# Differential attention: a unit's exponentials issued in the same turn as its scores

### What does this kernel compute?

```python
def _differential_attention(q1, q2, k1, k2, v, lam):
    ...
    for start in range(0, s_len, blk):
        end = start + blk
        ...
        mask = kpos[None, :] <= qpos[:, None]
        z1 = jnp.einsum('bhqd,bhkd->bhqk', q1[:, :, start:end], k1[:, :, :end]).astype(jnp.float32) * scale
        z2 = jnp.einsum('bhqd,bhkd->bhqk', q2[:, :, start:end], k2[:, :, :end]).astype(jnp.float32) * scale
        p1 = jax.nn.softmax(jnp.where(mask, z1, -jnp.inf), axis=-1)
        p2 = jax.nn.softmax(jnp.where(mask, z2, -jnp.inf), axis=-1)
        w = p1 - lam * p2
        outs.append(jnp.einsum('bhqk,bhkd->bhqd', w.astype(v.dtype), v[:, :, :end]))
    return jnp.concatenate(outs, axis=2)
```

### Which lines change?

ScalarE's program of the differential groups is reordered. Before, the exponentials of unit u + 2 were put on a list in the turn in which their scores are made, and issued in the turn after, behind that turn's copy of w_t and the copy of an output. After, they are issued in the same turn, ahead of the projection halves that `halves_around` calls late. With this kernel's sizes its early list is empty in every turn: the last matmul of each half comes after the point where the scores are made. So each copy or swap of a half now stands behind the exponentials of that turn. TensorE's, VectorE's and GpSimd's programs are the same as before.

```diff
+    def scored_at(self, k):
+
+        before = self.until[k - 1] if k else self.head
+        alone = (self.batches[k][0], 1) not in self.batches
+        return before + (self.until[k] - before) * 2 // 3 if alone and not self.sb else before
+
+    def halves_around(self, k):
+
+        at = self.halves_at(k)
+        return [i for i in at if 24 * (i + 1) <= self.scored_at(k)], [i for i in at if 24 * (i + 1) > self.scored_at(k)]
...
-                            before = G.until[k - 1] if k else G.head
-                            fill_to(before + (G.until[k] - before) * 2 // 3)
+                            fill_to(G.scored_at(k))
...
-                def project_done(k):
-                    for i in ([0] if k < 0 else G.halves_at(k)):
-                        t, h = i // 2, i % 2
...
+                def project_half(i):
+                    t, h = i // 2, i % 2
...
-                project_done(-1)
-                scored = []
+                project_half(0)
                 for k, (u, b) in enumerate(G.batches):
...
-                    else:
-
-                        while scored:
-                            exponentials(*scored.pop(0))
-                        if u + 2 < G.nunits:
-                            scored += [(u + 2, 0)] * (b == 0) + [(u + 2, 1)] * last_b
+                    early, late = G.halves_around(k)
+                    for i in early:
+                        project_half(i)
+                    if not G.sb and u + 2 < G.nunits:
+                        if b == 0:
+                            exponentials(u + 2, 0)
+                        if last_b:
+                            exponentials(u + 2, 1)
                     if G.last and 8 <= k < 11:
                         square(k - 8)
                     if stack_part(G, k) is not None:
                         stacks(g + 1, G.rope, stack_part(G, k))
-                    project_done(k)
+                    for i in late:
+                        project_half(i)
```

More of the change, by code:

```diff
@@ new lines, in project_half, with free @@
+                def project_half(i):
+                    t, h = i // 2, i % 2
+                    if G.is_rope(t):
+                        act.wait_ge(pj_done, G.tile(t) * 2 + (h + 1))
+                        if not (isinstance(g, int) and g == SB_GROUPS - 1 and i == 0):
+                            act.wait_ge(rp_done, G.roped(t, h))
+                        for qd in range(4):
+                            mm = act.activation(swap[32 * qd:32 * qd + 32, :],
+                                                p_proj[32 * (qd ^ 1):32 * (qd ^ 1) + 32, h, :], ACT.Copy)
+                        mm.then_inc(rp_swap, 1)
+                    else:
+                        def free():
+                            if G.last and t == 2:
+                                act.wait_ge(s_gst, 16 * 10)
+                            elif t == 2:
+                                act.wait_ge(tr_done, G.tr(2))
+                            else:
+                                act.wait_ge(st_act, g * 4 + 4)
+                                act.wait_ge(st_dve, g * 4 + 4)
+                                act.wait_ge(st_pool, g * 2 + 2)
+                        if t >= 3:
+                            gate_half(t, h)
+                        else:
+                            plain(G.tile(t), h, gst[0] if G.last and t == 2 else stage[t], free)
```

### What does the profiler show before the change?

The page is one execution under the profiler, slowest core; times in us unless marked ns, Lnnn a source line. Parts: engine busy times, 40 slices in busy tenths (PEclk is TensorE's granted clock), DMA queues, the critical chain, the costliest instruction groups (busy, mean ns, idle before and its releaser), DMA issues. The chain is left out here.

```text
span 1516.9 us, 19312 instructions
## 1 busy us (share of the span) xinstructions
PE 1475.1 (97%) x7152; PEld 1226.8 (81%) x7152; DVE 1007.9 (66%) x1232; ACT 666.8 (44%) x1035; POOL 328.2 (22%) x212
## 2 busy tenths in 40 slices
PE   8999999999999998999999999999999999999997
PEld 7788888887887787888787877888888888888886
DVE  3677877779866556553346688766665467668767
ACT  3455554546556555443021344444444344433343
POOL 2535444446432223210130140000000000000004
PEclk9999999999999999998999999999999999999999
DMA  5101112111110000110452233644442677935553
GB/s 177 56 29 57 56 43 70 55 55 56 43 57 28 29 14 28 39 48 12 136 183 107 89 110 116 217 153 153 153 153 97 215 275 256 325 137 194 194 196 137
DMA packets 111503, 172.40 MB, mean 114 GB/s; under 512 B 6080, under 2 KB 71616, under 8 KB 111296
## 3 DMA queue, kind: packets, MB, share of 16 engines
q1 hardware_dynamic: 111424, 171.33, 33.2%
HBM read 127.27 MB, written 44.04 MB: 113 GB/s over the span
## 5 line engine op out<-in xcount | busy, mean ns | idle before, releaser
L756 PE MATMUL p_proj<-xt_h,w_hi 128*128 128x512 f32 x640 | 254.6, 398 | 0.2 <-DVE xt_l L1589 0.2
L760 PE MATMUL p_proj<-xt_h,w_lo 128*128 128x512 f32 x640 | 253.5, 396 | 0.0
L758 PE MATMUL p_proj<-xt_l,w_hi 128*128 128x512 f32 x640 | 252.1, 394 | 0.0
L2265 POOL TENSOR_TENSOR w_lo<-w_raw,w_hi 128x1024 fp32r<-128x1024 f32 x48 | 120.4, 2508 | 240.2 <-DVE w_hi L1596 239.7
L760 PEld LDWEIGHTS p_proj<-xt_h,w_lo 128*128 128x128 f32 x640 | 120.8, 189 | 23.6
L756 PEld LDWEIGHTS p_proj<-xt_h,w_hi 128*128 128x128 f32 x640 | 120.8, 189 | 22.4 <-DVE xt_l L1589 0.6
L758 PEld LDWEIGHTS p_proj<-xt_l,w_hi 128*128 128x128 f32 x640 | 120.9, 189 | 20.7
L2378 POOL TENSOR_TENSOR row_odd<-row_odd,gains 128x1024 f32<-128x1024 f32 x4 | 10.4, 2622 | 580.7 <-ACT row_odd L1561 580.7
L1589 DVE TENSOR_TENSOR d_al<-f_a,d_ah 128x1024 fp32r<-128x1024 f32 x56 | 68.5, 1224 | 79.5 <-ACT d_ah L1479 79.5
L1479 ACT ACTIVATE d_ah<-f_a 128x1024 fp32r<-128x1024 f32 x56 | 59.2, 1057 | 134.0 <-PE p_av L1130 54.9
L1328 ACT ACTIVATE a_t<-p_tr 128x384 fp32r<-128x384 f32 (+3 forms) x96 | 47.2, 491 | 123.4 <-PE p_tr L858 123.3
(11 more groups left out here) (287 smaller groups left out, 3537.1 us busy)
## 6 DMA issues: line engine op xcount, KB each, us to landing
f_a<-h_terms SPq DMA_DIRECT2D x56, 512.0 KB, 3.4
w_raw<-w_in SPq DMA_DIRECT2D x40, 512.0 KB, 3.9
h_terms<-c SPq DMA_DIRECT2D x40, 512.0 KB, 3.2
f_b<-w_ff SPq DMA_DIRECT2D x40, 512.0 KB, 4.9
r<-w_ff SPq DMA_DIRECT2D x32, 512.0 KB, 4.0
gate_rows<-gst SPq DMA_DIRECT2D x12, 512.0 KB, 5.0
y<-x SPq DMA_DIRECT2D x8, 512.0 KB, 7.8
wo_raw<-w_out SPq DMA_DIRECT2D x8, 512.0 KB, 8.8
```

What stands on the lines that cost most here:

```text
L756: pe.matmul(o, w_hi[n_slot][:, k, :], xt_h[:, k, cols], start=(k == 0), stop=False)
L758: pe.matmul(o, w_hi[n_slot][:, k, :], xt_l[:, k, cols], start=False, stop=False)
L760: mm = pe.matmul(o, w_lo[n_slot][:, k, :], xt_h[:, k, cols], start=False, stop=(k == KT - 1))
L2265: pool.tensor_tensor(w_lo[slot][:, :, :], w_raw[:, :, :], w_hi[slot][:, :, :].bitcast(F32), ALU.subtract).then_inc(wt_lo, 1)
```

### How fast was the old version?

| | |
|---|---|
| median of 3 runs | 1520.76 us (1519.68 to 1521.26) |
| profiled execution, its time / span | 1519.07 us / 1516.9 us |
| granted TensorE clock, mean | 0.994 |
| PE busy | 1475.1 us (97%) |
| DVE busy | 1007.9 us (66%) |
| ACT busy | 666.8 us (44%) |
| POOL busy | 328.2 us (22%) |

### What was predicted before the run?

It took TensorE, 97% busy, to bound the kernel. Three rope groups at +2.0 us each, +6.0, and the last group at -2.8 made +3.2 us: 1524.0 us, between 1514.0 and 1530.0; slower by over 0.2% had 0.41.

### What happened to the run time?

The kernel now needs 0.63% more time.

The changed kernel takes 1531.02 us (median of 4 runs, 1527.17 to 1531.55) against 1520.9 us before: ratio 1.0063, 95% interval 1.005 to 1.0075, slower by 10.1 us. The forecast was 1524.0 us with a range up to 1530.0. The profiled executions are 1530.79 us (span 1528.8) and 1519.07 us (span 1516.9), 11.9 us of span apart.

What follows compares the result with a forecast made beforehand.

Steps and rivals of the forecast that it cites:

- The main cause: Rope groups: swap copies behind two exponentials come about 2.2 us later in turn 2, delaying VectorE's combination and TensorE's transposes.
- Score waits: Differential groups: 7.0 us of TensorE's score waits for exponentials over four groups mostly go, about 1.7 us a group.
- a rope group was priced at +2.0 us: Each of three rope groups: new waits less score waits and a little slack, +2.0 us each, +6.0 together.
- new waits of 4.2 us less 2.2 us: Each rope group: new waits of about 1.8 + 1.7 + 0.7 us, less score waits and a little slack, 2.2 us.
- a wait of 1.8 us: Unit 4's combination slides from 524.27 to about 526.2; TensorE wants to transpose at 524.4, having waited 0.5 us before.
- 0.7 for the late copies of turn 0: Turn 0 of each rope group: the same delay by late swap copies, but less, 0.7 us of new wait.
- 1.7 behind the copies of turn 5: Turn 5 of each rope group: half 3's swap holds up peaks and a combination TensorE already awaits; 1.7 us new wait.
- -2.8 us to group 7: Last group, without rope: gains its score waits and some of its transposes' waits, -2.8 us.
- The other side: VectorE, 66% busy, swallows late rope work; 7 of 13.4 us of waits go, 1514 us; faster by over 0.2% given 0.28.

### Why the direction was right and the size was not

The prediction said: no work is added, TensorE bounds the kernel, earlier exponentials remove the time that TensorE's score matmuls wait for a bank, but in the three rope groups (4 to 6, where projection halves are rotated) ScalarE's swap copies of these halves now stand behind the exponentials and delay VectorE's combination, for which TensorE's transposes wait. It forecast 1524.0 us, +3.2. The kernel took 1531.02, +10.1 us (+12.0 in the four groups of the profiled executions).

**The main cause is what it named.** In turns 0, 2 and 5 of the three rope groups ScalarE does the exponentials, which wait for VectorE's row peaks, ahead of the swap copies. The copies come late and VectorE waits for them (3.42 us at turn 2 of the second rope group). Its rope product and sum stand ahead of the combination, so the combination and the transposes are late too: TensorE waited 19.2 us for combinations instead of 6.4. With only the order of the copies and the exponentials exchanged, both still in the same turn, the kernel took 1512.53 us, 18.5 us less. With the exponentials early only in the turns without a copy of a half it took 1511.68 us. The order inside a turn therefore decides the sign: with the swap copies out of the way the kernel is 8 to 9 us faster than before, and with them behind the exponentials 10 us slower. Of the 8 to 9 us, the profiled executions show 5.3 and 6.7 in the four differential groups; about 2 us lie behind them, and their cause is open. No run kept the copies late and moved VectorE's rope work behind the combination instead; what that would give is not shown.

**Score waits, right.** It took back about 1.7 us of them a group; they fell from 9.6 to 0.9 us over the four groups, 2.2 a group.

**The step that failed: a rope group was priced at +2.0 us, and it cost 4.3, 3.8 and 5.3.** The +2.0 was new waits of 4.2 us less 2.2 us, with nothing for TensorE's clock. Two things were wrong in it.

First, the waits alone cost more. With eight matmuls put into each of the two longest waits of a rope group, the clock stayed at 1.00 in the first and the third of these groups, and they took 65.9 and 66.2 us against 62.4 and 62.8 before: 3.5 and 3.4 us more at the same clock. The added matmuls did not make the groups longer: each time they had ended when the combination did, within 0.1 us, or TensorE still waited up to 0.27 us for it behind them.

Second, PE's busy time grew as well, by 1.6, 1.4 and 2.9 us, for the same matmuls. This is TensorE's clock, granted at 0.97, 0.95 and 0.95 in the three groups against 1.00, 0.97 and 1.00 before. From the timeline behind a wait of 2.04 us in the second rope group of the changed kernel, matmuls of one form, a pair before the clock came back and a pair after:

```profile
520.22 0.63 PE L771 MATMUL p_proj<-xt_h,w_lo 128*128 128x512 f32 x1
520.65 0.63 PE L767 MATMUL p_proj<-xt_h,w_hi 128*128 128x512 f32 x1
...
524.66 0.39 PE L767 MATMUL p_proj<-xt_h,w_hi 128*128 128x512 f32 x1
524.89 0.39 PE L769 MATMUL p_proj<-xt_l,w_hi 128*128 128x512 f32 x1
```

They start 0.43 us apart and then 0.23: 1.2 and 2.4 GHz. Eight such matmuls lie behind that wait, about 1.6 us. In the run with the filled waits the three rope groups together shrank from 202.8 to 199.8 us, 3.0 of the 5.9 us that busy time had grown. The rest reappeared as waits: a slow TensorE hides part of the next wait, so the two terms cannot simply be added. How the extra loss divides between clock and waits is not settled more finely than that.

**The single waits, near in sum by luck.** Before the transposes of turn 4 it put a wait of 1.8 us; in the second rope group 1.25 were measured, behind matmuls at the slow clock. In the first, where the clock had not fallen in turn 2, it was 1.96, and 2.23 in the second with the waits filled. It put 0.7 for the late copies of turn 0; the transposes of turn 2 waited 2.04. It put 1.7 behind the copies of turn 5; the wait of turn 8, which was there before, grew from 2.06 to 2.89, and turn 7 waited 0.64 for a copy to w_t that stood behind the swap copies. Together that is 4.8 against its 4.2, and the net idle time of a rope group grew by 2.7, 2.4 and 2.4 us against its +2.0. But the near agreement comes from the slow clock, which shortened the wait of turn 4; without it the same group would have shown more.

**The last group was overrated.** It credited -2.8 us to group 7, which has no rope; the group gained 1.4, here and in the run with the early exponentials in this group alone (51.3 us instead of 52.7; 1517.41 us in all). Before, TensorE was idle there for only 52.7 - 51.06 = 1.6 us in all, at a clock of 1.00, so 2.8 could not have come back. The prediction had divided the score waits of a window evenly over the groups, without looking at that group's own stretch.

In the profiled executions, then, +7.5 us of idle time and +5.9 us of busy time in the rope groups, less 1.4 us in the last, stand where the prediction had +6.0 less 2.8.

**The other side** (VectorE swallows the late rope work, 1514 us) did not happen in this order. VectorE is busy for 66% of the span, but that could not help, since it does its list in order. On this the Trainium skill, page "PSUM — Partial Sum Buffer", section "Engine vs sequencer instructions", says that the queues of ScalarE, VectorE and GpSimdE are strict FIFO; the trace agrees, with exponentials finished at 526.4 us and their combination begun at 530.85, behind the rope sum.

### What carries over to other kernels?

Before an instruction that waits for another engine is moved forward in an engine's list, look at what it now stands ahead of, and follow that work to the next engine's list: here the exponentials were right to go early and wrong to go ahead of the copies that VectorE was held by. The same earlier exponentials cost 10 us on one side of those copies and gained 8 on the other. And where TensorE's idle time grows by pieces of about 2 us, compare its busy time for the same matmuls too: the clock may fall behind them. Busy time and idle time must then be followed together, stage by stage, as a slower engine waits less.

### What was not expected of the hardware?

- The clock does not fall behind every wait of 2 us. Before, a wait of 2.06 us in group 5 was followed by matmuls 0.43 us apart; one of 2.06 us in group 6, at the same place of the program, by matmuls 0.23 us apart. In the changed kernel a wait of 2.83 us in group 4 left the clock up. The length of the wait alone does not tell.
- VectorE's combination takes more than twice as long beside GpSimd's split of a weight tile (w_lo). For 512 columns it took 0.75 us in group 7 before, behind the end of such a split; 1.00 us in group 5 before, where it fell on the last part of one; and 1.97 us in group 5 of the changed kernel, where it started 0.94 us behind one. In turn 7 it starts 0.44 or 0.45 us behind a split in both kernels, and the combination of 896 columns takes 2.88 and 2.85 us, beside 1.02 for 768 columns and 1.28 for 1024 without a split beside them. From the timeline of the changed kernel:

```profile
537.23 1.02 DVE L1724 SCALAR_TENSOR_TENSOR e<-e,vecs,e 128x768 f32<-128x768 f32 x1
...
547.31 2.35 POOL L2276 TENSOR_TENSOR w_lo<-w_raw,w_hi 128x1024 fp32r<-128x1024 f32 x1 [2.54 <-DVE w_hi L1607]
...
547.76 2.85 DVE L1724 SCALAR_TENSOR_TENSOR be<-om,vecs,be 128x896 f32<-128x896 f32 x1
```

  That combination is what the longest wait of TensorE, 2.89 us, ends on. The Trainium skill, page "SBUF — State Buffer", section "SBUF: two separate sides", describes a port pair that VectorE and GpSimd share, held for a whole instruction by whichever starts first when VectorE reads two SBUF inputs. The trace fits that: the combination ends 0.95 us after GpSimd's instruction, a little less than the 1.02 to 1.28 us that the neighbouring sizes take in all without one. No run here moved one of the two to test it. The longer combinations are not what made the change slow: VectorE's busy time in group 4 is 37.99 us before, 39.33 in the changed kernel, and 39.47 in the kernel of 1511.68 us, with the exponentials early only in turns without a half.
